# A hybrid attention and state-space step: buffers of their own for the first adaLN weights, and a later load for the attention

## What was changed

The four first groups get a buffer each: RAW for the first, and ADA1, ADA2, ADA3 for the others, with a semaphore for each. SyncE issues their sixteen transfers with no wait between them, then the first qkv panels into RAW, each once the product of the first group has read its slot. The thresholds of `raw_in` are lowered by the twelve transfers that no longer go through RAW. The six loads for the attention (1.2 MB) leave their place behind x on ScalarE's queue and are issued after ScalarE has made the last tile of XH.

```diff
+ADA_APART = ADA_FIRST - SLOTS
 def ada_before(name):
-    return ADA_FIRST if name == "qkv" else ADA_SECOND if BASE[name] < BASE["glu"] else ADA
+    return SLOTS if name == "qkv" else ADA_SECOND - ADA_APART if BASE[name] < BASE["glu"] else ADA - ADA_APART
...
+        ADA1, ada_end = place("ADA1", [P, SLOTS, 2, 4 * P], at=common_end)
+        assert ada_end <= ln_end
+        ADA2, e = place("ADA2", [P, SLOTS, 2, 4 * P], at=e)
+        ADA3, e = place("ADA3", [P, SLOTS, 2, 4 * P], at=e)
+        ADA_BUF = [RAW[:, :].rearrange("p u k m -> p u (k m)").rearrange("p u (k n) -> p u k n", k=2),
+                   ADA1[:, :], ADA2[:, :], ADA3[:, :]]
...
+        ada_in = [sem(f"ada_in{g}") for g in range(3)]
...
+        def load_first_ada(sp):
+            w = I["w_ada"][0].rearrange("(u k p) n -> u p k n", p=P, u=SLOTS)
+            for group in range(GROUPS_IN[0]):
+                for u in range(SLOTS):
+                    sp.dma_start(ADA_BUF[group][:, u], w[u][:, :, SLOTS * P * group:SLOTS * P * group + SLOTS * P]
+                                 ).then_inc(raw_in[u] if group == 0 else ada_in[group - 1], 64)
...
                 for u in range(SLOTS):
-                    if k == 0:
-                        pe.wait_ge(raw_in[u], 64 * (group + 1) + 16 * before)
+                    if k == 0 and 0 < group < GROUPS_IN[0]:
+                        pe.wait_ge(ada_in[group - 1], 64 * SLOTS)
+                    elif k == 0:
+                        pe.wait_ge(raw_in[u], 64 * (group + 1) + 16 * before - (16 * ADA_APART if group else 0))
                     ins = nc.tensor.matmul(PS[QUAD * u:QUAD * u + QUAD, bank, :], SC[:, 2 * u + k, :],
-                                           RAW[:, u].rearrange("p k m -> p (k m)")[:, 512 * k:512 * k + 512],
+                                           ADA_BUF[group if group < GROUPS_IN[0] else 0][:, u, k],
                                            start=(k == 0), stop=(k == 1))
...
-            load_ada(sp, 0, ADA_FIRST, dense=0)
-            load_turn(sp, "qkv", 0, after_ada=ADA_FIRST)
+            load_first_ada(sp)
+            load_turn(sp, "qkv", 0, after_ada=SLOTS)
...
-            a.dma_start(MASK[:, :], I["k_masks"]).then_inc(attn_in, 16)
-            a.dma_start(ROPE[:, 0, :], I["k_rope"][0]).then_inc(attn_in, 16)
-            a.dma_start(ROPE[:, 1, :], I["k_rope"][1]).then_inc(attn_in, 16)
-            a.dma_start(CK[:, :], I["cache_k"][0, 0].rearrange("s h d -> s (h d)")).then_inc(attn_in, 16)
-            a.dma_start(CV[:, :], I["cache_v"][0, 0].rearrange("s h d -> s (h d)")).then_inc(attn_in, 16)
-            a.dma_start(SINK[:, :], I["attn_sink"][0:1, :].to_broadcast([P, HEADS])).then_inc(sink_in, 16)
...
             for u in range(SLOTS):
-                split_hi(u, u, first=True, ada=ADA_FIRST)
+                split_hi(u, u, first=True, ada=ada_before("qkv"))
             for k in range(KT):
                 act_high(0, k)
+            a.dma_start(MASK[:, :], I["k_masks"]).then_inc(attn_in, 16)
+            a.dma_start(ROPE[:, 0, :], I["k_rope"][0]).then_inc(attn_in, 16)
+            a.dma_start(ROPE[:, 1, :], I["k_rope"][1]).then_inc(attn_in, 16)
+            a.dma_start(CK[:, :], I["cache_k"][0, 0].rearrange("s h d -> s (h d)")).then_inc(attn_in, 16)
+            a.dma_start(CV[:, :], I["cache_v"][0, 0].rearrange("s h d -> s (h d)")).then_inc(attn_in, 16)
+            a.dma_start(SINK[:, :], I["attn_sink"][0:1, :].to_broadcast([P, HEADS])).then_inc(sink_in, 16)
             act_split_only("qkv")
```

More of the change, by code:

```diff
@@ L206, in hybrid_step @@
         SV, e = place("SV", [P, 2, P], at=e)
+        ADA1, ada_end = place("ADA1", [P, SLOTS, 2, 4 * P], at=common_end)
+        assert ada_end <= ln_end
+        ADA2, e = place("ADA2", [P, SLOTS, 2, 4 * P], at=e)
+        ADA3, e = place("ADA3", [P, SLOTS, 2, 4 * P], at=e)
+        assert e <= nc.sbuf_usable_end, (e, nc.sbuf_usable_end)
+        ADA_BUF = [RAW[:, :].rearrange("p u k m -> p u (k m)").rearrange("p u (k n) -> p u k n", k=2),
+                   ADA1[:, :], ADA2[:, :], ADA3[:, :]]
         QKVT, e = place("QKVT", [P, 12, TOK], at=common_end)
```

## The program it belongs to

```python
def ada_params(cvec, w, b):
    m = (jax.nn.silu(cvec) @ w + b).reshape(cvec.shape[0], 6, 1, D_MODEL)
    return [m[:, i] for i in range(6)]

def modulate(x, shift, scale):
    return x * (1 + scale) + shift

def trunk_layer(x, mods, mixer, ln_g, ln_b, w1, w3, w2):
    sh1, sc1, g1, sh2, sc2, g2 = mods
    out, extra = mixer(modulate(x, sh1, sc1))          # mixer: qkv = h @ w_qkv first
    x = layer_norm(DN_ALPHA * x + g1 * out, ln_g[0], ln_b[0])
    x = layer_norm(DN_ALPHA * x + g2 * swiglu(modulate(x, sh2, sc2), w1, w3, w2), ln_g[1], ln_b[1])
    return x, extra
```

## Baseline

| what | before |
|---|---|
| median of 3 runs | 1935.76 us |
| profiled execution, its own time | 1933.95 us |
| its span in the profile | 1932.2 us |
| TensorE matmul busy | 1695.9 us (88%) |
| VectorE busy | 977.4 us (51%) |
| ScalarE busy | 598.1 us (31%) |
| share of the chain that ended last: PE | 71% |
| the same: DVE, DMA | 10% each |
| the same: DMA RAW<-in_w_ada alone | 7% |
| mean DMA rate | 105 GB/s |

### Its profile

The page is one execution under the profiler, slowest core; times in us unless marked ns, Lnnn a source line. Parts: engine busy times, 40 slices in busy tenths (PEclk is TensorE's granted clock), DMA queues, the critical chain, the costliest instruction groups (busy, mean ns, idle before and its releaser), DMA issues.

```text
span 1932.2 us, 29375 instructions
## 1 busy us (share of the span) xinstructions
PE 1695.9 (88%) x11552; PEld 1549.0 (80%) x11552; DVE 977.4 (51%) x1734; ACT 598.1 (31%) x921; POOL 229.5 (12%) x217
## 2 busy tenths in 40 slices
PE   5797997969999999999598637899969999999992
PEld 2695444959999999999598107899969999999992
DVE  0436675698652674265953890132683232232357
ACT  2214665244321321133533023232253212211224
POOL 0000122232441153130020020000000000000000
PEclk9797998979999999999795778999979999999996
DMA  7531663412442443243186565332203222221201
GB/s 257 88 100 38 220 223 93 100 33 70 137 120 81 136 131 101 78 120 109 33 216 155 176 198 155 89 88 87 77 12 94 81 77 77 65 84 48 84 25 55
DMA packets 272671, 203.30 MB, mean 105 GB/s; under 512 B 30584, under 2 KB 238576, under 8 KB 272560
## 3 DMA queue, kind: packets, MB, share of 16 engines
q1 hardware_dynamic: 238752, 162.19, 28.4%
q10 hardware_dynamic: 27312, 23.93, 4.2%
q0 software_dynamic: 6496, 15.61, 3.0%
HBM read 177.05 MB, written 24.64 MB: 104 GB/s over the span
## 4 chain that ended last, share of the span: by engine, by line
PE 71%; DVE 10%; DMA 10%; SPq 2%; POOL 2%; issue 2%; ACT 2%; ACTq 1%; DVEq 0%; POOLq 0%
PE PS L465 61%; DMA RAW<-in_w_ada 7%; PE PS L540 3%; PE PS L1620 2%; DVE WL L435 1%; SPq L413 1%; DVE X L788 1%; PE PS L1641 1%; DVE RSTD L911 1%; DVE X L797 1%; PE PS L1517 1%; DVE ACC L793 1%; POOL MT L575 1%; DMA TOEP<-k_scratch 1%; DVE X L917 1%
## 5 line engine op out<-in xcount | busy, mean ns | idle before, releaser
L465 PE MATMUL PS<-XH,WH 128*128 128x320 f32 x2112 | 489.1, 313 | 53.7 <-DVE XL L966 37.3
L465 PE MATMUL PS<-XL,WH 128*128 128x320 f32 x2112 | 486.0, 311 | 0.0
L465 PE MATMUL PS<-XH,WL 128*128 128x320 f32 x2112 | 485.6, 311 | 0.0
L465 PEld LDWEIGHTS PS<-XH,WH 128*128 128x128 f32 x2112 | 357.0, 190 | 56.5 <-issue 54.5
L430 ACT ACTIVATE WH<-RAW 128x1024 fp32r<-128x1024 f32 x188 | 198.4, 1058 | 539.8 <-PE PS L465 525.6
L465 PEld LDWEIGHTS PS<-XL,WH 128*128 128x128 f32 x2112 | 357.2, 190 | 0.0
L465 PEld LDWEIGHTS PS<-XH,WL 128*128 128x128 f32 x2112 | 357.0, 190 | 0.0
L670 DVE TENSOR_TENSOR HT<-PS,GT 128x640 f32<-128x640 f32 x52 | 42.8, 824 | 423.0 <-PE PS L465 418.5
L435 DVE TENSOR_TENSOR WL<-RAW,WH 128x1024 fp32r<-128x1024 f32 x188 | 243.6, 1318 | 9.5 <-ACT WH L430 8.4
L465 PE MATMUL PS<-HH,WH 128*128 128x320 f32 x832 | 190.9, 310 | 0.0
L465 PE MATMUL PS<-HL,WH 128*128 128x320 f32 x832 | 189.8, 309 | 0.0
(11 more groups left out here) (244 smaller groups left out, 1742.2 us busy)
## 6 DMA issues: line engine op xcount, KB each, us to landing
RAW<-in_ffn_w SPq DMA_DIRECT2D x120, 512.0 KB
RAW<-in_w_ada SPq DMA_DIRECT2D x96, 512.0 KB
c_scratch<-G ACTq DMA_DIRECT2D x32, 256.0 KB, 3.5
b_scratch<-BP ACTq DMA_DIRECT2D x16, 512.0 KB, 2.6
BT<-b_scratch POOLq DMA_DIRECT2D x8, 1024.0 KB, 5.3
RAW<-in_ssm_w_glu SPq DMA_DIRECT2D x16, 512.0 KB
CPL<-c_scratch SPq DMA_DIRECT2D x8, 1024.0 KB, 5.1
RAW<-in_ffn_w SPq DMA_DIRECT2D x16, 384.0 KB
```

The costliest lines, as they stand in the source:

```text
L465: ins = nc.tensor.matmul(PS[:, 2 * u + h, 0:HALF], w[:, u, k, :], m[:, k, HALF * h:HALF * h + HALF], start=start, stop=stop)
```

## Timing with the edit

Faster: a run takes 1.1% less time than it did.

The kernel takes 1913.76 us, the median of 4 runs (1907.23 to 1915.62), against 1936.35 us before, also of 4 (1925.47 to 1936.96). The ratio is 0.9887 with a 95% interval of 0.985 to 0.9924: 22.6 us, or 1.1%, faster. The change is clear of the noise, but the interval does not settle whether it is over 1%. Against the 14 runs of the kernel before that were taken later, with the experiments (median 1934.01 us), the gain is 20.3 us.

A forecast was written before the change was run, and what follows sets the result against it. The first 68 us were taken as bound by transfers; removing buffer waits would start the qkv matmuls at 45 to 47.5 us, 20.5 to 22.5 earlier, shifting the rest whole: likeliest 1914 us, range 1905 to 1923.

The forecast's parts named there:

- The fourth group: adaLN's last first-stage weights: 5.1 MB in 15 us, then 6.0 MB in 16 to 18 us, landing at 31 to 33.
- These two terms: adaLN loading: first 15 us at 338 GB/s, then 6.0 MB at 331 to 350 GB/s, or at 380.
- The four qkv panels: Queued behind adaLN: 2.41 us apart, 9.6 us for four, the last landing at 40.5 to 42.6 instead of 63.2.
- Row copy, column products and modulation: Steps before the qkv matmuls, claimed to hide behind the qkv panels; no separate time given.
- x was to arrive as early as before: Input load: x's last transfer ends at 10.8 us; TensorE works off groups one to three while the fourth comes.
- the start of 45 us that it names: Early end of the forecast start of the qkv matmuls, 45 to 47.5 us, stated as 20.5 to 22.5 us earlier.
- the gain to pass whole to the end: After the qkv start: what follows, first the 87.11 us of qkv, should shift whole by 20.5 to 22.5 us.
- The way to the other side that it named: Clock stays at 1.2 GHz well into qkv after longer idling, and sixteen queued transfers slow x: ends at 1940 us.

## Looking back

### Why the prediction was right

The prediction said 1914 us, 1905 to 1923; the median is 1913.76. That it is hit to a fraction of a microsecond is luck: runs of the changed kernel lie between 1907 and 1916 us, and the gain is 20.3 or 22.6 us, depending on which runs of the kernel before it is taken from. The main cause of the outcome is the one named: the adaLN groups two to four and the first qkv panels had waited for slots of the one buffer, and the DMA engines stood still in those waits, while products of 4.2 to 5.2 us each read the slots (1.9 to 2.1 us for groups one to three now). With four buffers and the loads in a row they moved 408 GB/s from 15 to 30 us instead of 211, and the qkv matmuls started at 46.24 us instead of 68.01. With the buffers alone, the attention's loads back in their old place, the start was at 49.38 us and the time 0.9913 of before (0.9886 to 0.9941); with the attention's loads moved alone it was 1.0009 (0.9993 to 1.0025). So the buffers, with the loads queued in a row, made it; by the traces the later load adds 3.1 us to them, but nothing by itself.

Point by point:

- The fourth group was to land at 31 to 33 us, after 5.1 MB in the first 15 us and 6.0 MB at 331 to 380 GB/s. TensorE began on it at 31.57, so this holds, but with terms that are off and offset each other, which is luck. The first 15 us moved 324 GB/s and not 338. That the attention's loads had left this stretch does not settle why: three other kernels that also load them late moved 322, 325 and 335 there, so part of it is scatter. The rest went at 408 GB/s, not at the 331 to 350 worked out from the share of stretches with pauses, nor the 380 of the first. These two terms as measured give 30.3 us. The other 1.3 us were in no term: from 30 to 32 us the rate was down to 304 GB/s, with the qkv panels' short rows already among the transfers. A rate divided by a busy share is too low an estimate of the full rate here. A stretch without a pause gives it directly, and the kernel before had one: from 5 to 15 us it moved 397 GB/s. The Trainium skill, "HBM Reference" under Specifications (TRN2), says that a core streaming alone measures about 425 GB/s; the 408 seen here lie close to it.
- The four qkv panels were to take 9.6 us behind it, 2.41 us each, and the last to land at 40.5 to 42.6: its split began at 41.43. The splits of the third and fourth stood 2.46 us apart. The pace is in the main that of 256-byte rows: loaded as 512-byte rows the same bytes came at 295 instead of about 217 GB/s. The last microseconds of it were not at full rate (152 GB/s from 36 to 38 us, with the last panel not yet issued), so a little may be left there. The Trainium skill, "DMA: Bandwidth & Descriptors" under Specifications, gives 512 B as the smallest transfer for line rate. The trace agrees that 256 bytes are too small, but 512 bytes also stay well below the 408 GB/s of the 2 KB rows.
- Row copy, column products and modulation were to hide behind the panels: true, but with less room than it sounded. VectorE waited 0.64 us for the last panel. With the first panels loaded as 512-byte rows they came early, but the parameters came only at 40.31 us, and the start was no earlier (47.86 us). The two paths are now equally long but for that 0.64 us. From the last panel to the first matmul it took 4.8 us, as before.
- x was to arrive as early as before, and TensorE to work off three groups while the fourth is coming. x did: its slowest transfer took 8.2 us against 7.9. But it was copied out 1.3 us later than before, at 20.6 us, because the identity matrix that the transposes need landed at 10.8 us instead of 9.5. That is scatter between executions: where only the wait of the qkv panels was put back, the same transfers up to there brought it at 9.35 us. It cost nothing: TensorE still waited 1.65 us for the fourth group.
- The matmuls were to start 20.5 to 22.5 us earlier (the start of 45 us that it names would be 23.0), and the gain to pass whole to the end: the start moved by 21.8 us, the median fell by 22.6 us (20.3 against the later 14 runs), and the qkv stage kept its length (87.26 us, before 87.11). The attention's loads were issued in that stage, from 55.3 us on and in 2.8 us, without lengthening it, and the masks were first read at 138 us.
- The way to the other side that it named, a long stay at 1.2 GHz after the longer idle time, did not come: the matmuls ran at 0.73 us a pair for 5.5 us (46.2 to 51.7 us) and then at 0.46, as before for 4.9 us (68.0 to 72.9 us). The idle stretch before them had become shorter, 8.4 us instead of 12.2.

That the single waits are worth different amounts was not in the prediction. Putting back only the wait of the qkv panels for the fourth group moved the start to 52.28 us, 6.0 us later in its trace, and the time to 0.9922 of before (0.9891 to 0.9952); the remaining 15.7 us of the earlier start were there without queueing the panels.

### What to carry to other kernels

Where the reuse of a buffer gates a load, look for stretches in which the DMA share is well under full while an engine waits for a transfer: that gap is what more buffers, or an earlier issue into the free one, can win. After that the stage is worth bytes over rate, so only then does it pay to move other traffic out of it: the same move of 1.2 MB gave nothing before and 3 us behind the buffers. For the rate take a stretch in which the engines never pause (397 GB/s from 5 to 15 us here), not a rate divided by its share. Work out which other path comes in next before making the transfers still faster; here it was 0.64 us away.

### What the runs showed of the hardware

- In loads into 128 partitions the rate with all engines busy fell with the row: 408 GB/s at 2 KB (transfers of 512 KB), 295 GB/s at 512 bytes and about 217 GB/s at 256 bytes (both in transfers of 256 KB).
- SyncE's issue of an adaLN transfer took 0.39 us in the kernel before, with at most four outstanding, and 15.86 us for twelve, 1.3 us each, when they were issued in a row, close to the pace of the transfers (0.524 MB at 408 GB/s is 1.28 us). It is read as a full queue that holds the issue back, which no run tests by itself. So an issue in the chain can stand for the transfers before it.
- The product of the fourth group took 3.4 to 3.6 us in all four kernels that had the buffers, against 1.92 us for the first in three of them (2.73 us with the buffers alone), with the granted clock at 0.50 (1.2 GHz) where it began, after TensorE had waited 1.65 to 3.5 us; the small column products after it ran at 1.05 us in three of them and at 1.87 us in one.
